# A hybrid SGU and neighbourhood-attention layer in fp32r: tokens queued ahead of w_mod, vector splits moved between engines, output computed transposed

### What is the reference?

```python
shift, scale, gate = ada_params(c, w_ada, b_ada)            # silu(c) @ w_ada + b_ada
h  = rms_norm(x, norm_g) * (1.0 + scale) + shift
hc = rms_norm(ctx, norm_g) * (1.0 + cscale) + cshift
a_u, a_v, a_g, b_q, b_k, b_v, b_g = split(h @ w_in)         # (4096, 7 * 512)
q, k = rms_norm(b_q, q_norm_g), rms_norm(b_k, k_norm_g)     # per head of 64, 8 heads
ck, cv = split(hc @ w_in[:, KV_START:KV_END])               # ck normed like k
out_a = gelu(a_u) * (w_spatial . rms_norm(gelu(a_v)) + b_spatial) * silu(a_g)
out_b = neighborhood_attention(q, k, b_v, ck, cv, rpb) * silu(b_g)   # 8x16 window + 256 context keys
new_x = x + gate * (concatenate([out_a, out_b]) @ w_out)    # gate: one number per output channel
```

### What was edited?

The four transfers of `x_T` are all issued first; the first `w_mod` block is issued when the second of them has landed, the first weights when the fourth has, the second `w_mod` block when the first has. All eight squares and sums come before the conditioning work, and the dummy transposes become 42 and 6 (from 36 and 8). Of the twelve subtractions that VectorE did inside attention, four weight splits are done by VectorE ahead of or beside the first bias adds, four weight splits and the four splits of the SGU output go to GpSimd, and four of the weight blocks are rounded by ScalarE ahead of the first exponential. The output product has weights as the stationary operand and gives [channels, tokens]; the gate is then a column and one VectorE instruction multiplies and adds the residual, which is read transposed. The spreading transposes and `gate_bc` are gone. The host transposes the result back.

```diff
@@ -69,13 +69,13 @@
 B_RSTD = 4
-WARM_UP, WARM_ON = 36, 8
+WARM_UP, WARM_ON = 42, 6
 B_TURN = (1, 2, 3)
 FIRST_K, FIRST_V = (7, 5, 0, 1), (6, 2, 3)
 COL_BANKS, TOK_BANKS = (0, 1, 2, 3), (4, 5, 6, 7)
 B_SCORE = (2, 0)
 B_PT, B_O = 4, (6, 7)
-B_OUT = ((2, 3), (0, 1), (4, 5), (6, 7))
+B_OUT = (2, 3, 0, 1, 4, 5, 6, 7)
@@ -83,7 +83,7 @@
 QUERY_TURNS = {0: (0, 1), 1: (2,), 3: (3,)}
-POOL_SPLITS = range(NKV + 2 * KT, NKV + 3 * KT)
+POOL_SPLITS = (*range(NKV + 2 * KT, NKV + 3 * KT), *range(NIN + HALF, NIN + KT))
@@ -122,7 +122,7 @@
     mask_d = inp("mask", [NG, P, LAT])
-    y_d = nc.dram_tensor("y", [OWN, D], F32, kind="ExternalOutput").ap()
+    y_d = nc.dram_tensor("y", [D, OWN], F32, kind="ExternalOutput").ap()
     v_d = nc.dram_tensor("v_rows", [2, SLOTS, KC, DA], F32, kind="Internal").ap()
@@ -162,7 +162,6 @@
     v_ctx = sb("v_ctx", [P, CTX // P, DA])
-    gate_bc = sb("gate_bc", [P, D])
@@ -171,8 +170,8 @@
         + [(f"p_T{i}", [P, len(CHUNKS), P], F32) for i in range(2)],
-        [(f"x_res{i}", [P, D], F32) for i in range(OT)] + [(f"result{i}", [P, DA], F32) for i in range(4)])
-    x_res, result = out_bufs[:OT], out_bufs[OT:]
+        [("x_res", [P, KT, OWN], F32)] + [(f"result{i}", [P, OWN], F32) for i in range(4)])
+    x_res, result = out_bufs[0], out_bufs[1:]
     x_t, (sg_T,) = overlay("at_silu", [(f"x_t{i}", [P, D], F32) for i in range(2)],
...
@@ -281,8 +279,8 @@
         if n in POOL_SPLITS:
-            return w_split_pool, n - POOL_SPLITS.start + 1
-        return w_split, n + 1 - (len(POOL_SPLITS) if n >= POOL_SPLITS.stop else 0)
+            return w_split_pool, POOL_SPLITS.index(n) + 1
+        return w_split, n + 1 - sum(other < n for other in POOL_SPLITS)
@@ -292,7 +290,7 @@
-    late_splits = {RAMP + 2 + 2 * k: NIN + RAW + k for k in range(2 * HALF)}
+    late_loads = {BRING + 2 + k: NIN + HALF + k for k in range(HALF)} | {2 * H + 4 + k: NIN + KT + k for k in range(RAW)}
@@ -366,14 +364,15 @@
-            for i in range(2):
+            for i in range(KT // 2):
                 load_first(i)
             sp.dma_start(cols[:], cols_d).then_inc(cols_in, 16)
-            for i in range(2, KT // 2):
-                load_first(i)
+            sp.wait_ge(x_first_in[1], 16)
             load_mod(0)
+            sp.wait_ge(x_first_in[3], 16)
             for n in range(2):
                 load_w(n)
+            sp.wait_ge(wmod_in[0], 16)
             load_mod(1)
...
@@ -484,17 +482,15 @@
             sp.wait_ge(scored, ITEMS // 2)
-            for i in range(OT):
-                sp.dma_start(x_res[i][:], x_d[i]).then_inc(xres_in, 16)
+            for i in range(KT // 2):
+                sp.dma_start(x_res[:, 2 * i:2 * i + 2].rearrange("p k c -> p (k c)"), x_first_d[i]).then_inc(xres_in, 16)
             for n in range(NIN + KT + RAW, NW):
                 load_w(n)
-            for r in range(2 * OT):
-                i, half = divmod(r, 2)
-                sp.wait_ge(result_ready, r + 1)
-                sp.dma_start(y_d[i * P:(i + 1) * P, half * DA:(half + 1) * DA], result[r % 4][:]
-                             ).then_inc(y_out[r % 4], 16)
+            for n in range(KT):
+                sp.wait_ge(result_ready, n + 1)
+                sp.dma_start(y_d[n * P:(n + 1) * P, :], result[n % 4][:]).then_inc(y_out[n % 4], 16)
             for b in range(4):
-                sp.wait_ge(y_out[b], 16 * 2 * OT // 4)
+                sp.wait_ge(y_out[b], 16 * KT // 4)
...
@@ -569,8 +565,18 @@
                 mask_bias(BRING + 1 + c)
+            def split_outa(c):
+                pool.wait_ge(outa_rounded, c + 1)
+                nc.gpsimd.tensor_tensor(act_lo[:, c, :], branch[c][:], act_hi[:, c, :].bitcast(F32), ALU.subtract
+                                        ).then_inc(outa_split, 1)
+
             for t in range(BRING + 1 + GROUPS, ITEMS):
                 mask_bias(t)
+                k, odd = divmod(t - RAMP - BRING, 2)
+                if 0 <= k < GROUPS and not odd:
+                    split_outa(k)
+                if 0 <= k < HALF and odd:
+                    split_w(NIN + HALF + k)
@@ -749,15 +755,6 @@
-            def spread_gate():
-
-                pe.wait_ge(gate_summed, 1)
-                pe.wait_ge(ua_gelued, 2)
-                for i in range(KT):
-                    last = nc.tensor.transpose(bank_pairs[:, i * P:(i + 1) * P],
-                                               gate_col[:, i:i + 1].to_broadcast([P, P]), ident[:])
-                last.then_inc(gate_spread, 1)
-
             block_of_products(NKV + 2 * KT, TOK_BANKS, True, lambda t: pe.wait_ge(turned_split, TILES + t + 1), va_done)
@@ -783,7 +780,6 @@
                     pe.wait_ge(turned_split, TILES + OT)
-                    pe.wait_ge(gate_made, 1)
                 latent = [k_T[:, part, pair, 0:SLOTS * GW].rearrange("p (r c) -> p r c", c=GW)[
@@ -843,26 +839,23 @@
-            def out_products(i, half, second):
-
-                rows = slice(i * P, (i + 1) * P)
+            def out_products(n, second):
+
+                half, c = divmod(n, GROUPS)
                 n0 = NIN + second * KT + half * (KT // 2)
                 for j in range(KT // 2):
                     k = j + second * (KT // 2)
-                    if i == 0:
+                    if c == 0:
                         pe.wait_ge(*split_count(n0 + j))
-                    w = w_slot(n0 + j)
-                    last = three_products(banks[:, B_OUT[i][half]], (act_hi[:, k, rows], act_lo[:, k, rows]),
-                                          (w[:, 0, :], w[:, 1, :]), k == 0, k == KT - 1)
-                    if i == OT - 1 and not second:
+                    w, at = w_slot(n0 + j), slice(c * P, (c + 1) * P)
+                    last = three_products(banks[:, B_OUT[n]], (w[:, 0, at], w[:, 1, at]),
+                                          (act_hi[:, k, :], act_lo[:, k, :]), k == 0, k == KT - 1)
+                    if c == GROUPS - 1 and not second:
                         last.then_inc(w_used, 1)
                 if second:
                     last.then_inc(product, 1)
-
             def between_gates(step):
-                if step == 2:
-                    spread_gate()
                 if step == 3:
@@ -886,26 +879,25 @@
             pe.wait_ge(added, ITEMS)
-            pe.wait_ge(branch_used, 2 * GROUPS)
-            out_products(0, 0, False)
+            pe.wait_ge(outa_split, GROUPS)
+            out_products(0, False)
             sum_values(ITEMS // 2 - 2)
             turn_probs(ITEMS - 1)
-            out_products(0, 1, False)
+            out_products(1, False)
             turn_denominators(NG - 1)
-            out_products(1, 0, False)
+            out_products(2, False)
             sum_values(ITEMS // 2 - 1)
-            out_products(1, 1, False)
+            out_products(3, False)
             pe.wait_ge(p_copied_a, ITEMS)
             pe.wait_ge(p_copied_d, ITEMS)
-            for half in range(2):
-                out_products(2, half, False)
+            for n in range(4, 6):
+                out_products(n, False)
             pe.wait_ge(outb_made, NG)
-            for half in range(2):
-                out_products(3, half, False)
-            for i in range(OT):
-                pe.wait_ge(outb_split, NG // 2 * (i // 2 + 1))
-                for half in range(2):
-                    out_products(i, half, True)
+            for n in range(6, KT):
+                out_products(n, False)
+            pe.wait_ge(outb_split, NG)
+            for n in range(KT):
+                out_products(n, True)
@@ -997,11 +989,9 @@
-            for j in range(HALF):
+            for j in range(KT):
                 square_first(j)
             tanh_cond()
-            for j in range(HALF, KT):
-                square_first(j)
             take_mods(0)
@@ -1127,6 +1117,8 @@
+            for k in range(HALF):
+                round_w(NIN + k)
             for t in range(2):
@@ -1148,8 +1140,8 @@
                     round_outa(c)
-                if c < 2 * HALF and odd:
-                    round_w(NIN + c)
+                if c < HALF and odd:
+                    round_w(NIN + HALF + c)
                 if t >= H + 5 and t % H == 5:
@@ -1273,7 +1265,7 @@
-            for j in range(1, HALF):
+            for j in range(1, KT):
                 add_squares(j)
@@ -1291,8 +1283,6 @@
-            for j in range(HALF, KT):
-                add_squares(j)
             dve.wait_ge(first_summed, 1)
@@ -1438,12 +1428,8 @@
                                                in1=mixed[:, c, :], op0=ALU.mult, op1=ALU.mult).then_inc(branch_used, 1)
-            split_w(n + HALF)
-            dve.wait_ge(gate_spread, 1)
-            nc.vector.tensor_copy(gate_bc[:], bank_pairs[:, 0:D]).then_inc(gate_made, 1)
-            for k in range(HALF + 1, KT):
+            for k in range(HALF, KT):
                 split_w(n + k)
-            n += KT
@@ -1473,14 +1459,11 @@
-            def split_outa(c):
-                dve.wait_ge(outa_rounded, c + 1)
```

(45 more changed lines are left out.)

### What did one profiled run look like?

How to read it: one execution, slowest core, us unless ns; L and a number is a source line. 1 busy time by engine, 2 the same in 40 slices (tenths; PEclk the granted TensorE clock), 3 DMA queues, 4 the chain that set the end, 5 groups by cost and what they waited for, 6 DMA issues and landing times.

```text
span 387.3 us, 6095 instructions; the slowest of 8 cores (382.7 to 387.3 us)
## 1 busy us (share of the span) xinstructions
PE 373.3 (96%) x2250; PEld 306.3 (79%) x2250; DVE 219.5 (57%) x478; ACT 169.2 (44%) x353; POOL 87.3 (23%) x82
## 2 busy tenths in 40 slices
PE   8699999999999999999999999999998999999995
PEld 8586668888888888888888888877877878788884
DVE  1465456784656613878325782254698777411744
ACT  3343335563435331626337622344787775501300
POOL 2100001350222110072350710025464545000000
PEclk9879999999999999999999999999999999999999
DMA  7998774348877536755459055141657683600422
GB/s 203 295 333 280 238 224 159 98 119 195 196 155 158 106 120 178 238 184 166 158 134 305 27 166 145 30 148 49 179 158 226 188 240 98 203 17 0 133 93 102
DMA packets 40642, 62.41 MB, mean 161 GB/s; under 512 B 17604, under 2 KB 22212, under 8 KB 39588
## 3 DMA queue, kind: packets, MB, share of 16 engines
q1 hardware_dynamic: 40612, 62.02, 55.3%
HBM read 57.29 MB, written 7.01 MB: 166 GB/s over the span
## 4 chain that ended last, share of the span: by engine, by line
PE 87%; DVE 5%; issue 3%; DMA 3%; SPq 0%; ACT 0%; DVEq 0%
PE banks L307 23%; PE banks L309 23%; PE banks L308 23%; PE banks L795 5%; PE banks L808 3%; PE banks L830 3%; DMA x_T<-x_first 3%; PE banks L636 2%; PE banks L596 2%; DVE scores L1456 2%; PE banks L614 1%; PE banks L771 1%; PE banks L649 1%; DVE w_a L1169 1%; DVE act_lo L1525 1%
## 5 line engine op out<-in xcount | busy, mean ns | idle before, releaser
L307 PE MATMUL banks<-w_a,act_hi 128*128 128x512 f32 x160 | 64.0, 400 | 0.0
L308 PE MATMUL banks<-w_a,act_hi 128*128 128x512 f32 x160 | 62.4, 390 | 0.0
L309 PE MATMUL banks<-w_a,act_lo 128*128 128x512 f32 x160 | 62.4, 390 | 0.0
L1169 DVE TENSOR_TENSOR w_a<-w_raw,w_a 128x512 fp32r<-128x512 f32 x56 | 39.0, 718 | 36.6 <-ACT w_a L922 36.6
L922 ACT ACTIVATE w_a<-w_raw 128x512 fp32r<-128x512 f32 x64 | 38.3, 627 | 33.5 <-DMA w_raw<-weights 22.9
L555 POOL TENSOR_TENSOR bias<-mask,bias 128x440 f32<-128x440 f32 x32 | 37.9, 1190 | 27.5 <-DMA bias<-bias_tables 27.5
L307 PE MATMUL banks<-act_hi,w_a 128*128 128x512 f32 x96 | 38.2, 398 | 0.0
L308 PE MATMUL banks<-act_lo,w_a 128*128 128x512 f32 x96 | 37.4, 390 | 0.0
L309 PE MATMUL banks<-act_hi,w_a 128*128 128x512 f32 x96 | 37.4, 390 | 0.0
L307 PEld LDWEIGHTS banks<-w_a,act_hi 128*128 128x128 f32 x160 | 30.2, 189 | 8.8 <-issue 3.1
L521 POOL TENSOR_TENSOR h_rstd<-h_meansq,minus_half 128x8 f32<-128x8 f32 x14 | 23.9, 1710 | 53.7 <-DVE h_meansq L1211 53.7
(11 more groups left out here) (129 smaller groups left out, 666.9 us busy)
## 6 DMA issues: line engine op xcount, KB each, us to landing
w_raw<-weights SPq DMA_DIRECT2D x72, 256.0 KB, 4.3
mod_blocks<-w_mod SPq DMA_DIRECT2D x8, 1024.0 KB, 9.8
bias<-bias_tables SPq DMA_DIRECT2D x32, 220.0 KB, 3.2
w_gate<-w_gate SPq DMA_DIRECT2D x8, 512.0 KB, 5.6
x_t<-x_rows SPq DMA_DIRECT2D x6, 512.0 KB, 6.7
x_cols<-x_columns SPq DMA_DIRECT2D x6, 512.0 KB, 8.4
v_win<-v_rows SPq DMA_DIRECT2D x12, 240.0 KB, 4.5
v_rows<-v_sb SPq DMA_DIRECT2D x32, 80.0 KB
```

What stands on the lines that cost most here:

```text
L307: nc.tensor.matmul(bank, left[0], right[0], start=first, stop=False)
L308: nc.tensor.matmul(bank, left[0], right[1], start=False, stop=False)
L309: return nc.tensor.matmul(bank, left[1], right[0], start=False, stop=last)
L1169: nc.vector.tensor_tensor(w[:, 1, :], raw[n % RAW][:], w[:, 0, :].bitcast(F32), ALU.subtract).then_inc(w_split, 1)
```

### What were the times without the change?

| | before |
|---|---|
| measured time | 389.84 us (388.77 to 389.84) |
| the profiled execution's own time | 389.13 us |
| its span, slowest core | 387.3 us |
| TensorE busy | 373.3 us (96%) |
| VectorE busy | 219.5 us (57%) |
| ScalarE busy | 169.2 us (44%) |
| GpSimd busy | 87.3 us (23%) |
| granted TensorE clock, 0 to 15 us | 1.00 |
| granted TensorE clock, 15 to 24 us | 0.62 |
| DMA rate, 0 to 15 us | 236 GB/s |
| DMA rate, 15 to 24 us | 329 GB/s |
| TensorE busy, 24 to 260 us | all but about 1 us |
| TensorE busy, 260 to 345 us | 79.9 of 85 us |
| one weight split on VectorE (mean of 56) | 718 ns |

### What was predicted before the run?

The prediction took TensorE to bound the kernel, busy 373.3 of 387.3 us. Head 2.7, attention 2.4, transposes 1.1 and tail 0.7 summed to 6.9 us off 389.84, about 383.0 us, between 380.3 and 386.3.

### Did it help?

The kernel now needs 1.2% more time.

The changed kernel takes 395.21 us (median of 4 runs, 391.95 to 395.95) against 389.42 us before (388.77 to 389.84): ratio 1.0125, 95% interval 1.0087 to 1.0164. The forecast was 383.0 us.

The account below looks back on a forecast made before the run.

Parts of the forecast that it names:

- The tokens land earlier, so the first product starts 2.7 us sooner.: Head: tokens there near 10.5 us instead of 13, first product near 20.5 instead of 23.2, 2.7 us saved.
- the end near 14.1 that the prediction gave the warm-up: Head: the longer warm-up, 84 halves at 145 ns, blocks the sums until near 14.1 us.
- The 23.2 from which the prediction started: Head: the old kernel's first product start, in us, expected to move to near 20.5.
- w_mod keeps up with the stream of products: Head: w_mod should keep up, since the stream of products draws less than the queue gives; no loss counted.
- Twelve subtractions out of VectorE's order give 2.4 us of attention.: Attention: removing 8.6 us of subtractions from VectorE's order should remove about half of TensorE's waits, 2.4 us.
- may slow some of it: Attention: the added GpSimd work may slow some of the chain; no size given.
- The vanished transposes give 1.1 us, the shorter tail 0.7 us.: Gate and tail: eight vanished transposes give 1.1 us; one of two vector instructions lost from the tail gives 0.69.
- The way to the other side: Rival: later w_mod starves key and value products by 5 us or more, GpSimd queue delays biases; 391.5 us.

### Why was the prediction wrong?

The prediction was 383.0 us, a gain of 6.9; the change made the kernel 5.8 us slower, 395.21 against 389.42.

**The main cause is that VectorE was locked out by GpSimd.** The change gives GpSimd eight more 128x512 subtractions of about 1.3 us, one behind every bias mask of 1.1 us, so that it works without a gap for some 20 us. In that stretch VectorE has a subtraction with both inputs in SBUF. On the slowest core it took 7.62 us instead of 0.68 and ended half a microsecond after GpSimd's unbroken run; TensorE waited 6.8 us for the bias add behind it and came back with a granted clock of 0.50, the 1.2 GHz level, over the next 5 us, where a group of score products took 2.11 us instead of 1.22. That core needed 8 us more for attention than the mean of the other seven. GpSimd's run ended because VectorE stood still: the next table of biases is loaded when VectorE has made a bias add, so GpSimd used up the three that it had. With the attention part of the change alone on the old kernel the time was 395.60 us against 388.53, and the three cores of its profiled run with a subtraction of 7.4 to 8.3 us were the three that ended last, 8 us behind the mean of the other five. With that subtraction moved eight items later, VectorE's next instruction from SBUF to SBUF (which spreads the reciprocals of the softmax sums) took 2.95 to 5.85 us instead of 0.43 on all eight cores, and the time was 392.32 us against 388.53. With the same work on GpSimd placed behind every second bias, and queue order, dummy transposes and squares as before the change, it was 385.02 us against 389.46, and neither of these two instructions lasted over 1.8 us in that stretch.

The Trainium skill, "SBUF — State Buffer", section "Who interferes with whom", states that a VectorE instruction with two SBUF inputs, beside a GpSimd instruction that reads SBUF, or a `tensor_scalar` in a two-port mode, shares a port pair with GpSimd under an exclusive lock. The traces agree on who is hit: the subtraction with two SBUF inputs (up to 8.26 us), and, when that was moved away, the `tensor_scalar` that spreads the reciprocals from SBUF to SBUF (up to 5.86 us; that it runs in a two-port mode no trace names); the bias adds and copies that read PSUM kept their 0.87 and 0.42 us in the same stretch. The same section of the Trainium skill has the loser wait until the other's instruction finishes. By that, an estimate, it would have waited 1.3 us at most, the longest GpSimd instruction in that stretch. The runs show more: it can wait through six further GpSimd instructions beyond the one under way.

**The second cause is in the head: the three queue waits starved the products.** With the twelve subtractions back in VectorE's order, the kernel with the waits took 390.54 us against 388.53 for the kernel before, and without them 386.59 against 389.46; by the ratios to the kernel before, 1.0048 and 0.9936, the waits cost about 4.4 us. With them single cores moved as little as 211 GB/s in the first 23 us, where 269 to 281 was the rule before the change, and the streamed keys and values (from the first key product to the first key norm) took up to 52.0 us instead of 46.8 to 47.4.

Point by point:

- *The tokens land earlier, so the first product starts 2.7 us sooner.* Failed. The figure was read from the one core with the latest tokens, whose sums began at 15.35 us; over eight cores they began at 14.14 us on the mean, and at 14.09 after the change. On five of them TensorE now goes from the longer warm-up to the sums without a wait, which is the end near 14.1 that the prediction gave the warm-up. The shorter chain after the sums was given back to a wait for the first `w_mod` block (1.5 us on core 7). First product, mean of eight cores: 21.61 us before, 21.45 after. The 23.2 from which the prediction started is where the second warm-up ends in its rows; the first product of that core has its record at 22.88.
- *w_mod keeps up with the stream of products*, a loss put at nothing. Failed, by 0.8 to 4.0 us of the streamed keys and values per core, against their old mean of 47.0. The draw of the products was compared with what the queue can give. On a core that moved 230 GB/s in the first 23 us with the waits and 271 without, the missing 0.9 MB are nearly one `w_mod` block.
- *Twelve subtractions out of VectorE's order give 2.4 us of attention.* The mechanism and its size held where nothing was blocked: from the first to the last masked score 77.9 us became 75.2, 2.7 less, and with the twelve back in place it was 77.7. What failed was the clause that GpSimd's extra work "may slow some of it", put at nothing in the sum: it was weighed as a small cost for all, and was one of 8 us for one core in eight.
- *The vanished transposes give 1.1 us, the shorter tail 0.7 us.* Nearly held: from the first biased mix of the SGU branch to the first masked score the mean fell from 25.0 to 24.1 us, 0.9, and from the last score to the last result 52.36 became 51.69. By its own row the eight transposes were 1.2 us, not 1.1; their record in the kernel before has 1.03.
- The way to the other side that the prediction named, 391.5 us by starved products and late biases, was half right: the starvation came, but the biases were hardly late: in the changed kernel VectorE waited once for a bias mask, for 1.0 to 1.2 us, on four of the eight cores, and never on the slowest. Any slowdown over 0.3% was given too small a chance, 0.03.

The gains add up to about 4.4 us, and the longer stage of keys and values took back half of that: the spans of the seven undisturbed cores averaged 383.6 us, against 385.8 for the eight before. But the time is that of the slowest of eight, and each loss needs to hit only one.

### What carries over to other kernels?

Before moving elementwise work to GpSimd, list the VectorE instructions in that stretch that go from SBUF to SBUF, look whether they already take longer on some cores (0.68 us on four, 1.6 on four in the kernel before), and leave GpSimd idle between its own: here the eight subtractions back to back made the old kernel 7 us slower, and with the same eight spaced attention fell from 77.9 us to 75.7. When a stall takes a new victim as the old one is moved away, mend the blocker. And read every core: a wait put before a transfer to favour another may look harmless on one core and empty the queue of its neighbour.

### What did the runs show of the hardware that wasn't expected?

- VectorE can lose to GpSimd several times in a row (7.62 us, through six instructions of 1.1 to 1.3 us), while on other cores of the same launch the same instruction slipped in within 0.74 to 1.72 us. What decides that stayed open. The moment of arrival is hardly all of it: on two cores of that launch the subtraction started 0.96 and 0.95 us into a bias mask of 1.14 us, and took 7.62 us on one and 0.74 on the other, where GpSimd's next subtraction took 1.75 us instead of 1.3. Nor is a gap always needed: in the kernel with the moved subtraction and the old head one spread of the reciprocals got through after 3.72 us, 2 us before GpSimd's run ended.
- Holding transfers back lowered what a core got in total, unevenly: 211 to 267 GB/s per core in the first 23 us in the changed kernel, 269 to 281 before, 264 to 282 with the waits gone. Why some cores lost more than others stays open.
